# Split weights of the gates and the QK projection, placed 16 or 64 bytes behind the activations modulo 512 bytes

### Which function is being tuned?

```python
h = rms_norm(x, norm_mix_g[layer])
proj = h @ w_in[layer]
(a_q, a_k, a_v, f_q, f_k, f_v, f_gate, s_q, s_k, s_v,
 d_q, d_k, d_v, i_q, i_k, i_w, gate_cols) = jnp.split(proj, offsets, axis=-1)
...
g_swa, g_fox, g_sb, g_dsa = jnp.split(jax.nn.sigmoid(gate_cols), N_BRANCHES, axis=-1)
merged = (g_swa * (o_swa @ wb[0]) + g_fox * (o_fox @ wb[1])
          + g_sb * (o_sb @ wb[2]) + g_dsa * (o_dsa @ wb[3]))
x = x + merged @ w_out[layer]
...
x = x + y.reshape(b, s, D_MODEL)      # y: mixture of experts
```

### Which lines change?

The two parts of a buffer pair become two slices of one tile, which is 512 bytes longer than both. The first slice begins 4 words (16 bytes) into the tile for even chunks and 16 words (64 bytes) for odd ones, the second follows it directly. The tiles' lengths are multiples of 512 bytes, as before, so what is allocated behind them keeps its place modulo 512. Instructions, their order and their waits are the same.

```diff
+BEHIND = (4, 16)
+
+
 class GateStream:
 
 
     def __init__(self, nc, c, sem):
         sb = lambda n, s, d=F32: c.enter_context(nc.sbuf_tensor(n, s, d))
         self.raw = [sb(f"gs_raw{s}", [P, KC * P]) for s in range(3)]
-        self.wh = [sb(f"gs_wh{s}", [P, KC, P], FR) for s in range(2)]
-        self.wl = [sb(f"gs_wl{s}", [P, KC, P], FR) for s in range(2)]
+        both = [sb(f"gs_w{s}", [P, 2 * KC * P + P], FR) for s in range(2)]
+        part = lambda s, n: both[s][:, BEHIND[s] + n * KC * P:BEHIND[s] + (n + 1) * KC * P].rearrange("p (k n) -> p k n", k=KC)
+        self.wh = [part(s, 0) for s in range(2)]
+        self.wl = [part(s, 1) for s in range(2)]
         self.out_parts = [sb(f"gs_out{part}", [P, T], FR) for part in ("_hi", "_lo")]
```

### What does the profiler show before the change?

How to read it: one execution, slowest core, us unless ns; L and a number is a source line. 1 busy time by engine, 2 the same in 40 slices (tenths; PEclk the granted TensorE clock), 3 DMA queues, 4 the chain that set the end, 5 groups by cost and what they waited for, 6 DMA issues and landing times. The chain is left out here.

```text
span 1762.1 us, 25342 instructions
## 1 busy us (share of the span) xinstructions
PE 1686.9 (96%) x8669; PEld 1403.6 (80%) x8671; DVE 1283.1 (73%) x1687; ACT 886.9 (50%) x1123; POOL 355.9 (20%) x293
## 2 busy tenths in 40 slices
PE   7999999999999999999999999689999999999996
PEld 5887888787888877899987788568888888877774
DVE  4024888699999807877648853488888888888884
ACT  6115662211111114677751111478778877777774
POOL 3111122332222210010000000174222221321221
PEclk9999999999999998999999999899999999999998
DMA  5325333422222437446508645489999999999993
GB/s 197 98 101 155 108 130 133 159 99 96 96 96 96 125 92 163 106 115 137 149 17 266 204 153 204 198 307 378 364 365 355 362 354 356 357 349 352 367 367 86
DMA packets 110225, 361.71 MB, mean 205 GB/s; under 512 B 18379, under 2 KB 22475, under 8 KB 110144
## 3 DMA queue, kind: packets, MB, share of 16 engines
q1 hardware_dynamic: 96644, 339.38, 55.8%
q0 software_dynamic: 13504, 21.28, 4.8%
HBM read 315.51 MB, written 62.91 MB: 215 GB/s over the span
## 5 line engine op out<-in xcount | busy, mean ns | idle before, releaser
L1843 DVE TENSOR_TENSOR ex_wl<-ex_raw,ex_wh 128x2048 fp32r<-128x2048 f32 x192 | 436.9, 2289 | 79.4 <-ACT ex_wh L1839 78.2
L1839 ACT ACTIVATE ex_wh<-ex_raw 128x2048 fp32r<-128x2048 f32 x192 | 367.4, 1916 | 109.8 <-DMA ex_raw<-in_w_expert_up 52.4
L91 PE MATMUL gs_banks<-hT_hi,gs_wh 128*128 128x512 f32 x512 | 199.8, 390 | 2.5 <-POOL gs_wl L779 1.3
L93 PE MATMUL gs_banks<-hT_hi,gs_wl 128*128 128x512 f32 x512 | 199.2, 389 | 0.0
L92 PE MATMUL gs_banks<-hT_lo,gs_wh 128*128 128x512 f32 x512 | 199.2, 389 | 0.0
L835 ACT ACTIVATE gs_wh<-gs_raw 128x1024 fp32r<-128x1024 f32 x30 | 31.8, 1061 | 253.2 <-PE gs_banks L93 253.2
L899 DVE MATCH_REPLACE8 selm<-sg_top,selm 128x512 f32<-128x512 f32 (+5 forms) x160 | 138.6, 872 | 0.0
L895 DVE MAX8 sg_top<-selm 128x8 f32<-128x512 f32 (+5 forms) x160 | 133.9, 876 | 0.0
L1693 PE MATMUL at_ops<-at_v,at_pT 128*128 128x65 f32 (+1 forms) x984 | 126.6, 272 | 0.0
L1693 PEld LDWEIGHTS at_ops<-at_v,at_pT 128*128 128x128 f32 x984 | 121.7, 194 | 0.9
L779 POOL TENSOR_TENSOR gs_wl<-gs_raw,gs_wh 128x1024 fp32r<-128x1024 f32 x30 | 73.0, 2436 | 238.6 <-ACT gs_wh L835 238.6
(11 more groups left out here) (363 smaller groups left out, 3681.6 us busy)
## 6 DMA issues: line engine op xcount, KB each, us to landing
ex_raw<-in_w_expert_up SPq DMA_DIRECT2D x128, 1024.0 KB
ex_raw<-in_w_expert_down SPq DMA_DIRECT2D x64, 1024.0 KB
gs_raw<-in_w_gate SPq DMA_DIRECT2D x32, 512.0 KB, 3.4
gatesT<-sg_go SPq DMA_DIRECT2D x32, 512.0 KB, 2.6
selm<-gatesT SPq DMA_DIRECT2D x32, 512.0 KB, 4.4
at_qk<-qkh SPq DMA_DIRECT2D x52, 256.0 KB
at_qk<-qkl SPq DMA_DIRECT2D x44, 256.0 KB
gs_raw<-in_w_qk SPq DMA_DIRECT2D x17, 512.0 KB, 4.9
```

What stands on the lines that cost most here:

```text
L91: pe.matmul(out, a_hi, b_hi, start=(k == 0), stop=False)
L93: last = pe.matmul(out, a_lo, b_hi, start=False, stop=(k == len(lhs) - 1))
L1839: act.activation(ring.wh[r][:, :, :], ring.raw[slot][:, :, :], ACT.Copy).then_inc(ring.w_high, 1)
L1843: dve.tensor_tensor(ring.wl[r][:, :, :], ring.raw[slot][:, :, :], ring.wh[r][:, :, :].bitcast(F32), ALU.subtract).then_inc(ring.w_low, 1)
```

### How long did it take before?

| what | value |
| --- | --- |
| time, median of 3 runs | 1760.59 us (1757.59 to 1762.76) |
| profiled execution | span 1762.1 us; its own time lies among the runs 1757.59, 1760.59 and 1762.76 us |
| TensorE matmul busy | 1686.9 us, 96% |
| VectorE busy | 1283.1 us, 73% |
| ScalarE busy | 886.9 us, 50% |
| gate matmuls (lines 91, 92, 93) | 512 each, mean 390, 389 and 389 ns |
| QK matmuls (lines 627, 628, 629) | 272 each, mean 391, 389 and 390 ns |
| weight loads of the gates (lines 91, 92, 93) | 512 each, mean 188 ns |
| granted TensorE clock, mean | 0.985 |

### What was expected?

TensorE was taken to bound the QK projection and the gates. From 1760.6 us with no gain, 2352 products at 4 ns less each (9.4 us) gave 1751 us, range 1731 to 1767.

### Did it help?

Change in run time: +0.73%.

| | before | after |
| --- | --- | --- |
| time, median | 1761.67 us (4 runs) | 1772.63 us (1770.15 to 1775.13, 4 runs) |
| ratio to before, 95% interval | | 1.0073 [1.0054, 1.0092] |
| span of the profiled execution | 1762.1 us | 1768.6 us (its own time 1770.15 us) |
| VectorE busy | 1283.1 us | 1283.2 us |
| ScalarE busy | 886.9 us | 886.9 us |

The kernel became slower by 0.73%, about 12.9 us by the ratio (the medians differ by 11.0 us). The granted clock of TensorE was 1.00 in both stages, before and after. The timeline of TensorE after the change, in the gates, first in a chunk of the first buffer pair (16 bytes behind) and then in one of the second (64 bytes behind); columns as in the rows of before: start us, us, engine, line, operation, out<-in.

What follows compares the result with a forecast made beforehand.

Steps and rivals of the forecast that it cites:

- TensorE bounds both stages: QK projection (90 to 302.5 us) and gates (302.5 to 659.4 us): TensorE waits hardly at all, weight loads sit under running products.
- the splits' writes lie off the path: Splits on ScalarE and GpSimd write to shifted places; claimed off the path, adding nothing to TensorE.
- a change of the step goes through to the end: After the gates: VectorE's selection ends well before they do, so a shorter stage carries through to the end.
- the 13.4 ns by which a step exceeds its 512 columns: Gates: 0.2267 us a step against an estimated 0.2133 for 512 columns; all of it over 2352 products would be 31.5 us.
- 4 ns for each of 2352 products: QK and gate products: likeliest gain from the shift, a third of 13.4 ns each, 9.4 us in all.
- an ideal step: Gates: 512 columns, counted as one a cycle at 2.4 GHz, would take an estimated 0.2133 us a product.
- a hint: V projection: operands about 128 bytes apart, steps 0.2325 us, 5.8 ns longer; not proof, since more transfers run beside it.
- the slower time at 1774 us: QK projection and gates: the shift makes load and product collide more, 2352 x 5.8 ns = 13.6 us; slower had chance 0.17.

### Why was the prediction wrong?

**The main cause.** The change moved the weights away from the activations' place (the byte at which an operand begins, modulo 256), and nearly every product became longer: the step from one matmul's start to the next went from 226.7 to 233 ns, at 16 bytes as at 64; only one chunk of 48 products at 16 bytes kept 226.7. Over 2352 products this made the QK projection 4.2 us and the gates 9.2 us longer, 13.4 us together, where the time's ratio gives 12.9 us. With the shifts set to 0 and all else of the change kept, the kernel took 1761.23 us, ratio 0.9992 [0.9979, 1.0004]. With activations and weights both moved by 64 bytes it took 1762.26 us at 226.7 ns a step, so it is the distance of the two and not the weights' own place. Why a distance costs time is not shown.

**Right: what bounds the stages.** The prediction held that TensorE bounds both stages, that the splits' writes lie off the path, and that a change of the step goes through to the end. The waits of TensorE came to 2.0 us in 90 to 330 us and 0.6 us in 330 to 672 us (in the kernel before to 3.9 us, of which the prediction left out one of 1.4), ScalarE and GpSimd kept waiting on it, and the 13.4 us of the two stages arrived as 12.9.

**Wrong: the step that failed.** It took the 13.4 ns by which a step exceeds its 512 columns for collisions that come from weights and activations lying at one place, and let the shift win a third of them back, 4 ns for each of 2352 products, 9.4 us less in all. The sign was wrong: the products lost some 6.5 ns each. One place is the best of those tried: distances of 16, 64, 128 and 192 bytes gave 233.3, 232.9, 232.4 and 229.0 ns, and none went under 226.7 in the mean. A gap over an ideal step was read as if it were known to be caused by the place, only since a load runs under each product; nothing in the rows tied the two together. Where those 13.4 ns come from stays open. The Trainium skill ("TensorE: Matmul & The Clock Gate", Back-to-back issue gap) gives 518 cycles for 512 columns at full clock as the gap of an isolated product, an estimated 215.8 ns, and about 131 ns for a stream of weight loads and products. The measurement differs: the steps here are 226.7 ns in the mean at best, longer than either.

**The evidence was there.** The V projection's operands lay 128 bytes apart and its step was 232.5 ns, 5.8 ns over the gates' step; the prediction named that as a hint, and put the slower time at 1774 us for it with a chance of 0.17. The measured 1772.63 us is close to that price. That it came so close is in part luck: the shift cost more a product than that hint said, and two waits became shorter. The hint was discounted for the transfers that run beside the V projection. With `hT` moved by 64 bytes the V step fell to 228.7 ns with the same transfers, so the place had set it. Two stretches of one kernel with the same shape and engine, one with its operands at one place and one not, were a measurement of the very thing that the change altered, and should have outweighed an argument from an ideal.

**The size.** 2352 products at 6.6 ns would be 15.5 us; 13.4 us came. Where QK products meet score or mean products, whose operands lie elsewhere, steps did not grow by the full amount (for some of these pairs not at all), one chunk of the gates kept the old step, and two waits became shorter: that for the gates' low part (1.3 to 0.6 us) and that for `pj_ik` (1.4 to 0.8 us).

**Two read ports.** The Trainium skill ("SBUF — State Buffer", A bandwidth-pool intuition that's wrong) states that the weight load has a second read port, independent of the one for the moving operand. By that alone the distance of the two would not be expected to matter. The measurement decides: it matters by up to 6.6 ns of 233. Which of the two reads is held up, and where, is not shown: the load's own record grew by 2 ns at most on average, the step by 6.6.

### What carries over to other kernels?

When every product brings new weights, and TensorE waits for nothing, look at the places of the stationary and the moving operand modulo 256 bytes: lay them out at distance 0. Here that was worth 5.7 to 6.6 ns of 233 against 16, 64 and 128 bytes, and 2.3 against 192. Read the step from start to start in the timeline, for each stage, and compare stages of one shape before reasoning from an ideal; a stage with a shorter step shows what a layout can reach, and a stage with a longer one what it may cost.

### What was not expected of the hardware?

The step depends on the distance of the two operands modulo 256 bytes: 226.7 ns at 0 and at 256, 233.3 at 16, 232.9 at 64, 232.4 at 128, 229.0 at 192. A shift of 16 bytes costs as much as one of 64, and weights 64 bytes ahead cost on average a third of weights 64 bytes behind, one product in three nothing. Both operands moved together by 64 bytes cost nothing, though they then lie off a 256-byte boundary. The distance is not all: one chunk at 16 bytes stepped at 226.7 ns from the third product to the last. What decides there stays open.
